# The gate multiply of each row pair moves from VectorE to GpSimd, in front of the gathers

**Profile.** The page is one execution under the profiler, slowest core; times in us unless marked ns, Lnnn a source line. Parts: engine busy times, 40 slices in busy tenths (PEclk is TensorE's granted clock), DMA queues, the critical chain, the costliest instruction groups (busy, mean ns, idle before and its releaser), DMA issues.

```text
span 1379.2 us, 15322 instructions
## 1 busy us (share of the span) xinstructions
PE 1251.6 (91%) x5496; PEld 862.0 (63%) x5496; DVE 949.1 (69%) x1981; ACT 587.7 (43%) x1046; POOL 279.3 (20%) x281
## 2 busy tenths in 40 slices
PE   9999999888887878878787779799999999999998
PEld 8887898444342434334243224488788888888887
DVE  6767667887777777777777776755756556777445
ACT  5657554333222232322222233465556744654334
POOL 1000002454444344343434344000000000000000
PEclk9999999999999999999999999999999999999999
DMA  7543439999999999999999999744354445455551
GB/s 290 207 168 119 173 126 375 380 421 422 422 420 422 421 422 421 421 421 422 416 421 417 422 406 408 301 152 174 120 192 168 153 160 184 175 184 185 199 195 62
DMA packets 57267, 398.73 MB, mean 289 GB/s; under 512 B 7128, under 2 KB 7640, under 8 KB 9448
## 3 DMA queue, kind: packets, MB, share of 16 engines
q0 software_dynamic: 36864, 268.45, 47.1%
q1 hardware_dynamic: 18288, 126.10, 25.7%
q10 hardware_dynamic: 2040, 3.19, 0.7%
HBM read 396.67 MB, written 1.05 MB: 288 GB/s over the span
## 4 chain that ended last, share of the span: by engine, by line
PE 60%; DMA 28%; DVE 8%; ACT 3%; issue 1%; POOL 0%; SPq 0%; ACTq 0%; DVEq 0%
PE ps L863 36%; DMA B<-in_ex,eidx 27%; PE ps L1248 10%; PE ps L891 4%; DVE B L2623 4%; PE ps L892 2%; DVE hl L2113 1%; ACT diags L1810 1%; PE ps L1143 1%; ACT hl L1535 1%; ACT av_ L1803 1%; PE ps L1126 1%; PE ps L1108 1%; DMA ring<-in_wt 0%; DVE av_ L2631 0%
## 5 line engine op out<-in xcount | busy, mean ns | idle before, releaser
L1248 PE MATMUL ps<-B,diags 128*128 128x512 f32 x1024 | 482.4, 616 | 115.2 <-ACT diags L1810 114.9
L1248 PEld LDWEIGHTS ps<-B,diags 128*128 128x128 f32 x1024 | 189.1, 194 | 378.8 <-issue 194.9
L827 POOL DMA_INDIRECT B<-in_ex,eidx x256 | 273.2, 1067 | 584.1 <-PE ps L1248 351.0
L2623 DVE CUSTOM_DVE_ANT_0 B<-B 128x1024 f32<-128x1024 f32 x256 | 310.8, 1221 | 110.4 <-DMA B<-in_ex,eidx 109.6
L2113 DVE TENSOR_TENSOR hl<-ring,hl 128x2048 fp32r<-128x2048 f32 x110 | 251.7, 2290 | 171.0 <-ACT hl L1535 170.8
L1535 ACT ACTIVATE hl<-ring 128x2048 fp32r<-128x2048 f32 x110 | 210.1, 1912 | 131.4 <-PE ps L863 128.5
L863 PE MATMUL ps<-hl,XT 128*128 128x512 f32 (+1 forms) x888 | 205.5, 390 | 4.6 <-DVE hl L2113 4.1
L863 PE MATMUL ps<-hl,R 128*128 128x512 f32 x900 | 209.2, 391 | 0.3 <-DVE R L2129 0.3
L1803 ACT ACTIVATE av_<-av_ 128x2 f32<-128x2 f32 x128 | 26.0, 203 | 409.7 <-DVE av_ L2623 409.7
L863 PEld LDWEIGHTS ps<-hl,R 128*128 128x128 f32 x900 | 167.7, 188 | 35.6 <-DVE R L2129 0.7
L863 PEld LDWEIGHTS ps<-hl,XT 128*128 128x128 f32 x888 | 163.6, 189 | 40.6 <-DVE hl L2113 5.6
(11 more groups left out here) (394 smaller groups left out, 1028.6 us busy)
## 6 DMA issues: line engine op xcount, KB each, us to landing
ring<-in_wt SPq DMA_DIRECT2D x112, 1024.0 KB, 4.8
raw<-in_wt SPq DMA_DIRECT2D x4, 1024.0 KB, 6.8
B<-in_ex,eidx POOLq DMA_INDIRECT x256, 13.0
X<-in_x SPq DMA_DIRECT2D x2, 512.0 KB, 4.4
B<-in_mem ACTq DMA_DIRECT2D x1, 1024.0 KB, 9.2
PW<-in_wple SPq DMA_DIRECT2D x1, 1024.0 KB, 7.3
ring<-in_wt SPq DMA_DIRECT2D x2, 512.0 KB, 4.1
out<-B SPq DMA_DIRECT2D x3, 256.0 KB, 2.0
```

The costliest lines, as they stand in the source:

```text
L827: e.indirect_dma_start(out=rows[i % NG][:, :], out_offset=None, in_=A["ex"], in_offset=bass.IndirectOffsetOnAxis(ap=eidx[:, tb, s:s + 1], ...
L1248: m = e.matmul(acc[tb][hf][:, :], diags[:, i % 4, :], rows[i % NG][:, 1024 + 512 * hf:1536 + 512 * hf], start=(s == 0), stop=(s == 127))
L2623: m = e.tensor_tensor_reduce(R[:, 0:1024], R[:, 0:1024], XG[:, tb, :], 1.0, 0.0, ALU.mult, ALU.add, av_[:, tb, s + z:s + z + 1])
```

**Timings so far.**

- time, median of 3 (lowest, highest): 1377.4 us (1376.64, 1379.05)
- the profiled execution: 1380.91 us, span 1379.2 us
- busy: PE, DVE, ACT, POOL: 91%, 69%, 43%, 20%
- gathers (L827), 256 on POOL: 273.2 us, 1067 ns each, 13.0 us to landing (median)
- dot products (L2623), 256 on DVE: 310.8 us, 1221 ns each
- gate multiply (L2631), 128 on DVE: 20.7 us, 162 ns each, 37.7 us idle before it
- matmuls of the up rows (L1248), 1024 on PE: 482.4 us
- chain that ended last: PE 60%, DMA 28%, DVE 8%, ACT 3%

**Task.**

```python
def peer_ffn(xn, w_pq, sub_keys1, sub_keys2, expert_down, expert_up):
    ...
        g = jax.nn.softmax(top_s, axis=-1)
        u = expert_down[eidx]
        a = jax.nn.gelu(jnp.einsum('thkd,td->thk', u, xb), approximate=False)
        coef = (g * a.astype(jnp.float32)).astype(xb.dtype)
        return jnp.einsum('thk,thkd->td', coef, expert_up[eidx])
```

**Change tried.** The multiply leaves VectorE's program. GpSimd does it, for pair n, directly in front of the two gathers that reuse pair n's places; the multiplies of the last four pairs follow the last gather. VectorE no longer waits for the gelu, and a new semaphore tells GpSimd that a head's weights are there.

```diff
+        wts = count("wts", HT)
...
+            def coefficient(n):
+
+                h, tb, s = n // 16, n // 8 % 2, 16 * (n // 16) + 2 * n % 16
+                if n % 8 == 0:
+                    e.wait_ge(*wts[h, tb])
+                e.wait_ge(*gelu[n])
+                e.tensor_tensor(av_[:, tb, s:s + 2], av_[:, tb, s:s + 2], gw[:, tb, s:s + 2],
+                                ALU.mult).then_inc(coef.sem)
...
             for i in range(256):
...
+                if i >= NG and i % 2 == 0:
+                    coefficient((i - NG) // 2)
                 if i >= NG:
                     e.wait_ge(*pe["ex", i - NG])
                 e.indirect_dma_start(out=rows[i % NG][:, :], out_offset=None, in_=A["ex"],
                                      in_offset=bass.IndirectOffsetOnAxis(ap=eidx[:, tb, s:s + 1], axis=0)
                                      ).then_inc(gath[i][0], 16)
+            for n in range(128 - NG // 2, 128):
+                coefficient(n)
...
-                ready[h, tb] = step(e.tensor_scalar(gj, gj, smx[:, 1:2], None, ALU.mult))
+                e.tensor_scalar(gj, gj, smx[:, 1:2], None, ALU.mult).then_inc(wts.sem)
...
-                    if h + tb > 0:
-                        e.wait_ge(*ready[h, tb])
...
-                            e.wait_ge(*ready[0, 0])
-                        e.wait_ge(*gelu[i // 2])
-                        e.tensor_tensor(av_[:, tb, s:s + 2], av_[:, tb, s:s + 2], gw[:, tb, s:s + 2],
-                                        ALU.mult).then_inc(coef.sem)
-                        if i == 0:
```

More of the change, by code:

```diff
@@ L2387, in _ @@
             e.tensor_tensor(qhT[:, :, 0:128], y[:, :, 0, :], qhT[:, :, 0:128], ALU.add).then_inc(qsum.sem)
-            ready = {}
             def top16(src, work, vals, places, used=None):
```

**Outcome.** Run time went up by 17.1%.

The changed kernel takes 1613.5 us (median of 6, 1605.23 to 1625.41), against 1378.8 us for the kernel before beside it (median of 6, of which one took 5213 us and the others 1376.64 to 1379.76): 1.171 times as long, 95% interval 1.1685 to 1.1733, so 235 us slower. The forecast had the side right and the size too small (1482 us).

What follows compares the result with a forecast made beforehand. The prediction took gathers to bound the kernel before (4.97 us a pair) and a closed loop after: 123 x (5.9 - 5.0) = 111 us, less some 5, so 1377 + 106 = 1483; it predicted 1482 us, range 1452 to 1518.

Steps and rivals of the forecast that it cites:

- The mechanism: a loop in place of the gathers' pace: On each pair, multiply, diagonals, matmuls, second gather's issue and next multiply form a closed loop of 5.66 to 5.86 us.
- The size: 5.9 us a pair, 106 us in all, so 1482 us: Over 123 pairs, 5.9 us each instead of 5.0 adds 111 us; the last four pairs give some 5 us back.
- the one from the diagonals to the second gather's issue: Within a pair's loop: 0.45 us from diagonals to first matmul, then 3.97 us to the second gather's issue.
- Matmuls at a lower clock: In the pair's loop, matmuls at a lower clock would delay the loop directly; no size of its own, within the 5.9 us.
- GpSimd's operations: In the loop: second issue 0.94 us, then 0.1 to 0.3; a small GpSimd operation may take more than VectorE's 0.16.
- VectorE's saving: 128 multiplies of 0.16 us and the waits for each gelu leave VectorE; little of that lies on the path.

**Why the kernel became slower, and why the prediction was too low.**

The main cause is the order on GpSimd. The next pair's multiply stands behind the gather that reuses this pair's second place, and that gather waits for this pair's last matmul. So multiply, diagonals, matmuls, gather's issue and next multiply form a closed loop, in which TensorE stands still while GpSimd makes the second issue and the multiply, and GpSimd makes neither before TensorE is done with the pair. The loop took 7.03 us a pair in the mean, where the gathers had allowed 4.97, and the kernel 1613.5 us instead of 1378.8. With the same multiplies on GpSimd, each one pair earlier, the kernel took 1378.3 us (1.0001 times the kernel before, 0.9991 to 1.0011). With the multiply back on VectorE, and only a clear of one element on GpSimd holding the diagonals back in the same order, it took 1572.2 us.

- *The mechanism: a loop in place of the gathers' pace.* Right. The forecast had added up the loop from steps read off the trace before, 5.66 to 5.86 us; the shortest loops took 5.62. The DMA share fell from 1.01 to between 0.81 and 0.84, and the gathers left the chain that ended last (28% to 0%).
- *The size: 5.9 us a pair, 106 us in all, so 1482 us.* This step failed: the forecast added up the steps as short rows show them, and put what they take beyond that at next to nothing. Its sum was 123 loops, each longer by 0.9 us than the 5.0 us that a pair had taken, less 5 us for the last pairs. With the measured 7.03 the sum is 123 x (7.03 - 5.0) - 5 = 245 us, and the profiled executions differ by 244.5. The step that was mis-sized most is the one from the diagonals to the second gather's issue, put at 4.42 us; it took 5.48 in the mean. Of the 1.41 us over the shortest loop, in the mean of 124 loops, 0.89 fell to the pair's matmuls, which took 4.59 us instead of 3.70, some 0.17 to waits of the second gather behind a long first issue, 0.19 to second issues that ran long and 0.17 to multiplies that ran long.
- *Matmuls at a lower clock.* The forecast named it and gave it next to nothing, without a number for it; in the kernel before, the granted clock was 0.98 in this stage. That clock belonged to TensorE's work there: of 108 groups of eight matmuls that stand whole in its timeline 3 took 5.3 us or more, the rest under 3.9. In the changed kernel it was 51 of 126, and the granted clock 0.83 to 0.87, between the levels of 1.2 and 2.4 GHz. The loop leaves TensorE idle for 1.9 us before a group (median), where it had been 1.3. With six more matmuls in that gap behind most pairs, and the order unchanged, the clock was 0.98, 10 of 126 such groups were slow, the matmuls took 0.17 us a pair beyond 3.70 instead of 0.89, the loop 6.35 us and the time 1542.4 us: 71 us less by adding work. The Trainium skill (TensorE: Matmul & The Clock Gate, section "HAM oscillation — how this bites in real kernels") describes matmul bursts that fall back to the lower clock because of the waits between them, there longer waits for DMA. This trace agrees in kind, with a granted clock of 0.83 to 0.87 in the stage, though its gaps are of some 1.9 us.
- *GpSimd's operations.* The forecast took the issue at its shortest, 0.94 us, and left a tenth or two for a slower multiply. In the changed kernel the multiply took 0.37 us in the mean and up to 1.27, at its shortest 0.20. Of 41 that ran over 0.3 us, 37 had begun while a dot product ran on VectorE, and each of these ended 0.04 to 0.07 us after it: one of 1.25 us began 0.03 us after a dot product did and ended 0.05 us after it. The Trainium skill (SBUF — State Buffer, section "Who interferes with whom") says that a VectorE instruction with two inputs in SBUF contends with a GpSimd instruction that reads SBUF, over a port that they share. The trace agrees, with these 37 of 41: the dot product reads a row and the tokens, the multiply two tiles in SBUF. That these stretches cost time only inside the loop is shown by the multiply one pair earlier, where they were 0.29 us in the mean and the time did not move. No run took the stretches, of multiplies and issues, away by themselves; their share in the loop, some 0.53 us, is read from the timeline and not shown by a run.
- *VectorE's saving.* 128 multiplies and the waits for gelus left VectorE, and brought nothing, as forecast: with the loop open and VectorE relieved of both, the time was that of before, since the gathers set the pace.

**What to carry to other kernels.**

When work moves to an engine that also issues transfers, write down what each instruction of that engine waits for, in its program order: an instruction that is needed early must not stand behind one that waits for the end of the step before. Half a step was enough here: with the multiply between the pair's two gathers the kernel took 1379.9 us, and behind both 1613.5 us. When a loop closes over several engines, don't price it by the shortest rows of the kernel before: TensorE's clock and the engines' collisions were measured while something else set the pace, and every stretch that was hidden then is paid in the loop.

**What the runs showed of the hardware that was not expected.**

Extra matmuls made a kernel faster by 71 us (1613.5 to 1542.4), because TensorE kept its full clock: 0.98 granted instead of 0.83 to 0.87, and 0.17 us a pair instead of 0.89 by which the matmuls ran over 3.70 us. Equal idle gaps went with either speed. From the timeline of the changed kernel, two groups of eight matmuls:

```profile
602.59 5.40 PE L1262 MATMUL ps<-B,diags 128*128 128x512 f32 x8 [1.92 <-ACT diags L1824]
...
1111.88 3.70 PE L1262 MATMUL ps<-B,diags 128*128 128x512 f32 x8 [1.92 <-ACT diags L1824]
```

Both stand behind 1.92 us of idle time, and one takes 1.70 us more: the gap just before a group does not tell its speed. The slow one began fast: its loads of weights start 0.85 us apart in the middle (at 604.66, 605.51 and 606.37), against 0.43 in the other, so the clock fell inside the group.

A gather's issue on GpSimd can take three times its shortest time beside VectorE. From the same timeline:

```profile
376.99 2.29 DVE L2127 TENSOR_TENSOR hl<-ring,hl 128x2048 fp32r<-128x2048 f32 x1 [7.04 <-ACT hl L1549]
377.18 2.94 POOL L839 DMA_INDIRECT B<-in_ex,eidx  x1 [2.75 <-PE ps L1262]
```

The subtraction on VectorE ends at 379.28 us and the issue at 380.12, 0.84 us later: about the time that a whole issue takes alone (0.94). In this trace each of the 11 issues over 2 us ended 0.82 to 0.84 us after a VectorE instruction beside which it had begun. It looks as if the issue began its work only when VectorE was done; which port or lock stands behind it, no run here shows.
